# The third layer's MLP in two phases: an up half by seven products, activations through DRAM, a down half in two super-blocks

## The diff under test

The MLP of the third layer (`mlp2`) gets its own functions. The up half takes the first two pairs of weight units plainly. The other 14 pairs take seven products each, over sums of token halves and halves of the inner dimension (12 matmuls per product). For this the sums of the input are formed once, over the space of `H`, which is written to DRAM and read back later. The squared activations, already as the quarters and sums that the down half multiplies, are stored to DRAM by GpSimd's queue. The down half then runs as two super-blocks of 2048 hidden rows; each takes seven products over four steps, 24 matmuls for each step and 96 for each product. Its weights and activations come from DRAM by SyncE's queue, and VectorE forms all sums and low parts. In the last product the four token tiles complete one after the other, each with one add to `H`. Cut to its core (the final loops, the order of TensorE and the DMA orders whole):

```diff
+TWO_PHASE = ("mlp2",)
+PAIRS = D_FF // (2 * P)
+PLAIN = FB // 2
+HALF_K = KT // 2
+SUPER = PAIRS // 2
+STEPS_OF = 4
...
+            if name in TWO_PHASE:
+                for j in range(FB):
+                    up(w1, j * P)
+                    units[-1].spot = (name, 0, "u", j)
+                units.append(Unit([], two_phase=(name, w1, w2)))
+                return
...
+PAIR_ORDER = (1, 0) + tuple(range(PLAIN, PAIRS))
+RESULT_SLOT = {"12": 1, "S1": 3, "22": 4, "21": 5, "S2": 6, "S4": 7}
+STORED_AS = {"21": "1", "22": "2", "S4": "3", "12": "4", "S1": "5", "S2": "6", "11": "7"}
...
+def pe_up_product(k, pe, on, name, p, n):
+    bank = {"1": n % 3, "6": n % 3, "5": n % 3, "3": n % 3, "7": 3 + n % 2, "4": 3 + n % 2, "2": 5 + n % 2}[p]
+    freed = {"1": (k.taken, (name, "1", n)), "2": (k.folded, (name, "11", n)), "6": (k.taken, (name, "6", n)),
+             "5": (k.folded, (name, "22", n)), "7": (k.taken, (name, "7", n)), "4": (k.folded, (name, "21", n)),
+             "3": (k.relu_done, (name, "12", n))}[p]
+    on.wait_ge(*k.lo.at("op", name, p, n))
+    if p in ("3", "5", "6", "7"):
+        on.wait_ge(*k.lo.at("us", name, p))
+    k.banks.take(on, (name, p, n), freed, slot=bank)
+    w_hi, w_lo, u_hi, u_lo = (f(k, p, part) for f in (up_weight, up_rows) for part in range(2))
+    for j in range(HALF_K):
+        m = three_passes(pe, k.psum[:, bank, :], w_hi[:, j, :], w_lo[:, j, :], u_hi[:, j, :], u_lo[:, j, :],
+                         p in ("1", "2", "7") and j == 0, j == HALF_K - 1, read_between=True)
+    m.then_inc(*k.up_done.inc(name, p, n))
...
+CHAIN_BANKS, OTHER_BANKS = (1, 2, 5, 7), (0, 3, 4, 6)
+DOWN_ORDER = ("1", "7", "6", "5", "4", "3", "2") * 2
+DOWN_STEPS = len(DOWN_ORDER) * STEPS_OF
...
+def pe_down_product(k, pe, on, name, i):
+    p = DOWN_ORDER[i]
+    banks = CHAIN_BANKS if p in CHAIN else OTHER_BANKS
+    first, last = p in ("1", "2", "7"), i == len(DOWN_ORDER) - 1
+    def part(d, t):
+        g = STEPS_OF * i + d
+        on.wait_ge(*k.lo.at("act", name, g))
+        on.wait_ge(*k.lo.at("weight", name, g))
+        if d == 0:
+            k.banks.take(on, (name, "down", i, t), (k.h_added, (name, i, t)), slot=banks[t])
+        s = slice(t * P, (t + 1) * P)
+        a_hi, a_lo, w_hi, w_lo = (f(k, g, part) for f in (down_act, down_weight) for part in range(2))
+        for j in range(2):
+            m = three_passes(pe, k.psum[:, banks[t], :], a_hi[:, j, s], a_lo[:, j, s], w_hi[:, j, :], w_lo[:, j, :],
+                             first and (d, j) == (0, 0), (d, j) == (STEPS_OF - 1, 1), read_between=True)
+        return m
+    for d in range(2 if last else STEPS_OF):
+        for t in range(TPC):
+            m = part(d, t)
+            if d == STEPS_OF - 1:
+                m.then_inc(*k.down_done.inc(name, i, t))
+        if d < STEPS_OF - 1:
+            m.then_inc(*k.down_done.inc(name, "step", STEPS_OF * i + d))
+        else:
+            k.down_done.also(name, "step", STEPS_OF * i + d)
+    if last:
+        for t in range(TPC):
+            for d in range(2, STEPS_OF):
+                m = part(d, t)
+            m.then_inc(*k.down_done.inc(name, i, t))
...
+def pe_two_phase(k, pe, on, name, before):
+    stage = (name, 0)
+    ups = [mlp_unit(k, name, 0, "u", j) for j in range(FB)]
+    for i, c in up_order(0):
+        if (i, c) == (FB - 1, 0):
+            pe_boundary_rest(k, pe, on, before)
+        pe_up_tile(k, pe, on, stage, ups[i], i, c, before)
+        k.freed[ups[i].s] = k.up_done, (stage, i, c)
+    for p in ("1", "2", "7"):
+        pe_up_product(k, pe, on, name, p, PLAIN)
+    for n in range(PLAIN, PAIRS):
+        pe_up_product(k, pe, on, name, "6", n)
+        if n + 1 < PAIRS:
+            pe_up_product(k, pe, on, name, "1", n + 1)
+        pe_up_product(k, pe, on, name, "5", n)
+        if n + 1 < PAIRS:
+            pe_up_product(k, pe, on, name, "2", n + 1)
+            pe_up_product(k, pe, on, name, "7", n + 1)
+        pe_up_product(k, pe, on, name, "4", n)
+        pe_up_product(k, pe, on, name, "3", n)
+    for i in range(len(DOWN_ORDER)):
+        pe_down_product(k, pe, on, name, i)
...
+def dve_row_sums(k, dve, on, name, before):
+    v11, v12, v21, v22 = (k.stash[c, half] for c in range(NCH) for half in range(2))
+    on.wait_ge(*k.lo.now())
+    dve.tensor_tensor(v22[:], v21[:], v22[:], ALU.add).then_inc(*k.folded.inc(name, "rows", "5"))
+    on.wait_ge(*k.folded.now())
+    dve.tensor_tensor(v21[:], v11[:], v21[:], ALU.subtract).then_inc(*k.folded.inc(name, "rows", "7"))
+    on.wait_ge(*k.folded.now())
+    dve.tensor_tensor(v11[:], v22[:], v11[:], ALU.subtract).then_inc(*k.folded.inc(name, "rows", "6"))
+    on.wait_ge(*k.folded.now())
+    dve.tensor_tensor(v12[:], v12[:], v11[:], ALU.subtract).then_inc(*k.folded.inc(name, "rows", "3"))
...
+def dve_weight_sums(k, dve, on, name, n, first=True, rest=True):
+    b11, b12, b21, b22, t2 = (up_source(k, p, n) for p in ("1", "7", "2", "3", "6"))
+    if first:
+        on.wait_ge(*k.pair_in[n % 2].at(name, n))
+        on.wait_ge(*k.lo.at("op", name, "1", n))
+        dve.tensor_tensor(b11, b12, b11, ALU.subtract).then_inc(*k.folded.inc(name, "op", "5", n))
+        on.wait_ge(*k.folded.now())
+        dve.tensor_tensor(b12, b22, b12, ALU.subtract).then_inc(*k.folded.inc(name, "op", "7", n))
+    if rest:
+        if n == PLAIN:
+            on.wait_ge(*k.up_done.at((name, 0), 1, 1))
+        if n >= PLAIN + 2:
+            on.wait_ge(*k.lo.at("op", name, "6", n - 2))
+        on.wait_ge(*k.folded.now())
+        dve.tensor_tensor(t2, b22, b11, ALU.subtract).then_inc(*k.folded.inc(name, "op", "6", n))
+        on.wait_ge(*k.lo.at("op", name, "2", n))
+        on.wait_ge(*k.folded.now())
+        dve.tensor_tensor(b21, b21, t2, ALU.subtract).then_inc(*k.folded.inc(name, "op", "4", n))
...
+def dve_result_sums(k, dve, on, name, n):
+    c11, c12, c21, c22, s1, s2, s4 = (result(k, what, n) for what in ("11", "12", "21", "22", "S1", "S2", "S4"))
+    for what in ("11", "12", "21", "22"):
+        on.wait_ge(*k.squared.at(name, what, n))
+    wait_result_slot(k, on, name, "S1", n)
+    dve.tensor_tensor(s1, c11, c12, ALU.add).then_inc(*k.folded.inc(name, "S1", n))
+    on.wait_ge(*k.folded.now())
+    dve.tensor_tensor(c11, c21, c11, ALU.subtract).then_inc(*k.folded.inc(name, "S3", n))
+    wait_result_slot(k, on, name, "S2", n)
+    dve.tensor_tensor(s2, s1, c21, ALU.subtract).then_inc(*k.folded.inc(name, "S2", n))
+    on.wait_ge(*k.folded.now())
+    wait_result_slot(k, on, name, "S4", n)
+    dve.tensor_tensor(s4, c22, s2, ALU.subtract).then_inc(*k.folded.inc(name, "S4", n))
...
+def act_down_weight(k, act, on, name, i, d):
+    p, g, s = DOWN_ORDER[i], STEPS_OF * i + d, i // len(PRODUCTS)
+    if p in ("1", "2", "3"):
+        on.wait_ge(*(k.even_in if p == "1" else k.odd_in)[d].at(name, s))
+    else:
+        on.wait_ge(*k.folded.at(name, "down", s, p, d))
+    if g >= 2:
+        on.wait_ge(*k.down_done.at(name, "step", g - 2))
+    else:
+        for last in (("1", "2"), ("7", "6"))[g]:
+            on.wait_ge(*k.up_done.at(name, last, PAIRS - 1))
+    act_hi(k, act, on, down_weight(k, g, 0), down_source(k, p, d), "weight", name, g)
...
+DOWN_SUMS_AFTER = {(0, 2): (("57", 0),), (0, 3): (("57", 1),), (1, 1): (("57", 2),), (1, 2): (("57", 3),),
+                   (1, 3): (("6", 0), ("6", 1)), (2, 1): (("6", 2), ("6", 3)), (2, 3): (("4", 0), ("4", 1)),
+                   (3, 1): (("4", 2),), (3, 2): (("4", 3),)}
...
+def act_two_phase(k, act, on, name, before):
...
+    act_result(k, act, on, name, "12", PAIRS - 1)
+    act_down_act(k, act, on, name, 1)
+    for i in range(len(DOWN_ORDER)):
+        for d in range(STEPS_OF):
+            if (i, d) != (0, 0):
+                act_down_act(k, act, on, name, STEPS_OF * i + d + 1)
+                act_down_weight(k, act, on, name, i, d)
+            if i == FIRST_DONE + 1:
+                act_root(k, act, on, P, "final", d)
+                act_finish_rest(k, act, on, d)
+    for t in range(TPC, TT):
+        act_finish(k, act, on, t)
...
+def dve_two_phase(k, dve, on, name, before):
...
+    dve_result_sums(k, dve, on, name, PAIRS - 1)
+    for i in range(len(DOWN_ORDER)):
+        for d in range(STEPS_OF):
+            if i == FIRST_DONE + 1 and d:
+                dve_finish_measure(k, dve, on, d)
+            if (i, d) != (0, 0):
+                dve_down_act(k, dve, on, name, STEPS_OF * i + d + 1)
+                dve_down_weight(k, dve, on, name, i, d)
+            if d == 0 and i:
+                for t in range(TPC):
+                    dve_down_add(k, dve, on, name, i - 1, t)
+            if i == FIRST_DONE + 1:
+                if d == 0:
+                    dve_finish_measure(k, dve, on, d)
+                else:
+                    dve_finish_gain(k, dve, on, d - 1)
+                dve_scale(k, dve, on, P, True, "final", d)
+            if (i, d) == (FIRST_DONE + 2, 1):
+                dve_finish_gain(k, dve, on, TPC - 1)
```

(337 more changed lines are left out.)

122 lines of the change are left out of this document (107 added, 15 removed).

## What the kernel has to compute

```python
h = h + jnp.square(jax.nn.relu(u @ w_up)) @ w_down     # u: 1024 x 1024, w_up: 1024 x 4096, w_down: 4096 x 1024
out = _rmsnorm(h, final_norm_g)
```

## Baseline

| what | value |
|---|---|
| time, median of 3 runs | 3223.01 us (3220.61 to 3226.84) |
| span of the profiled execution (its own time is not listed apart) | 3215.0 us |
| TensorE (PE) busy | 3112.9 us, 97% of the span, 14583 matmuls |
| VectorE (DVE) busy | 2101.0 us, 65% |
| ScalarE (ACT) busy | 1281.8 us, 40% |
| GpSimd (POOL) busy | 913.5 us, 28% |
| chain of waits that ended last | PE 79%, DVE 10%, ACT 6%, issue 3%, DMA 1% |
| high part of a 128x1024 weight page (L635, ACT) | 1046 ns each |
| low part of the same (L640, DVE) | 1475 ns each |
| HBM traffic over the span | 217.64 MB read, 15.73 MB written, 73 GB/s |

### Profiler output for the unedited kernel

How to read it: one execution, slowest core, us unless ns; L and a number is a source line. 1 busy time by engine, 2 the same in 40 slices (tenths; PEclk the granted TensorE clock), 3 DMA queues, 4 the chain that set the end, 5 groups by cost and what they waited for, 6 DMA issues and landing times.

```text
span 3215.0 us, 36441 instructions
## 1 busy us (share of the span) xinstructions
PE 3112.9 (97%) x14583; PEld 2564.3 (80%) x14583; DVE 2101.0 (65%) x2720; ACT 1281.8 (40%) x1867; POOL 913.5 (28%) x479
## 2 busy tenths in 40 slices
PE   7999999999999999999999999998999999999997
PEld 3888888778888888778788888887887788888886
DVE  4726588577777776776766665556897565555555
ACT  4411487363333333443533333336146533333332
POOL 0101234244444442403433333422001032222210
PEclk9999999999999999999999999999999999999999
DMA  7426321312332332110111111111121011111111
GB/s 238 148 101 197 97 60 44 110 39 93 105 105 93 105 105 79 36 53 27 44 49 52 53 53 53 53 59 54 35 72 60 33 53 53 53 53 53 53 59 53
DMA packets 190483, 235.73 MB, mean 73 GB/s; under 512 B 9671, under 2 KB 149562, under 8 KB 190314
## 3 DMA queue, kind: packets, MB, share of 16 engines
q1 hardware_dynamic: 173338, 172.90, 17.2%
q10 hardware_dynamic: 8352, 30.41, 2.6%
q0 software_dynamic: 8624, 30.09, 2.5%
HBM read 217.64 MB, written 15.73 MB: 73 GB/s over the span
## 4 chain that ended last, share of the span: by engine, by line
PE 79%; DVE 10%; ACT 6%; issue 3%; DMA 1%; POOL 1%; SPq 0%; DVEq 0%; ACTq 0%; POOLq 0%
PE psum L629 25%; PE psum L631 24%; PE psum L630 24%; DVE page_r L640 2%; PE psum L1342 2%; DVE small L779 2%; ACT temp L960 1%; ACT page_r L635 1%; DVE U_lo L640 1%; ACT U_hi L635 1%; DMA page<-in_ada_w_dram 1%; DVE H L1622 1%; PE psum L1317 1%; PE psum L1318 1%; PE psum L825 1%
## 5 line engine op out<-in xcount | busy, mean ns | idle before, releaser
L629 PE MATMUL psum<-U_hi,page_r 128*128 128x512 f32 x2108 | 831.4, 394 | 23.9 <-DVE U_lo L640 9.2
L630 PE MATMUL psum<-U_lo,page_r 128*128 128x512 f32 x2108 | 823.6, 391 | 0.0
L631 PE MATMUL psum<-U_hi,page_r 128*128 128x512 f32 x2108 | 823.3, 391 | 0.0
L640 DVE TENSOR_TENSOR page_r<-page,page_r 128x1024 fp32r<-128x1024 f32 x231 | 339.5, 1475 | 336.6 <-ACT page_r L635 332.3
L629 PEld LDWEIGHTS psum<-U_hi,page_r 128*128 128x128 f32 x2108 | 397.3, 188 | 120.9 <-DVE U_lo L640 19.1
L635 ACT CAST page_r<-page 128x1024 fp32r<-128x1024 f32 x322 | 335.9, 1046 | 379.3 <-PE psum L631 96.1
L631 PEld LDWEIGHTS psum<-U_hi,page_r 128*128 128x128 f32 x2108 | 397.5, 189 | 83.9
L630 PEld LDWEIGHTS psum<-U_lo,page_r 128*128 128x128 f32 x2108 | 397.7, 189 | 79.7
L629 PE MATMUL psum<-page_r,act_page_r 128*128 128x512 f32 x1176 | 457.5, 389 | 0.0
L630 PE MATMUL psum<-page_r,act_page_r 128*128 128x512 f32 x1176 | 457.5, 389 | 0.0
L2391 ACT ACTIVATE temp<-psum 128x512 f32<-128x512 f32 x192 | 114.6, 597 | 855.3 <-PE psum L631 811.1
(11 more groups left out here) (334 smaller groups left out, 4313.4 us busy)
## 6 DMA issues: line engine op xcount, KB each, us to landing
page<-in_mlp_w_dram SPq DMA_DIRECT2D x128, 512.0 KB, 4.1
page<-in_ada_w_dram SPq DMA_DIRECT2D x48, 512.0 KB, 5.0
page<-in_w_in_dram SPq DMA_DIRECT2D x38, 512.0 KB, 4.1
page<-in_w_up_dram SPq DMA_DIRECT2D x32, 512.0 KB, 4.1
page<-in_w_down_dram SPq DMA_DIRECT2D x32, 512.0 KB, 4.1
ada_land<-in_ada_w_dram ACTq DMA_DIRECT2D x24, 512.0 KB, 4.6
sum_page<-in_ada_w_dram ACTq DMA_DIRECT2D x12, 512.0 KB, 5.5
act_page<-in_ada_w_dram ACTq DMA_DIRECT2D x12, 512.0 KB, 9.3
```

The source lines that it names most:

```text
L629: pe.matmul(out, l_hi, r_hi, start=start, stop=False, skip_group_check=read_between)
L630: pe.matmul(out, l_hi, r_lo, start=False, stop=False, skip_group_check=read_between)
L631: return pe.matmul(out, l_lo, r_hi, start=False, stop=stop, skip_group_check=read_between)
L640: return dve.tensor_tensor(lo, src, hi.bitcast(F32), ALU.subtract).then_inc(*k.lo.inc(*key))
```

## Forecast, written ahead of the run

The prediction took TensorE to bound the kernel (busy all 80 us mid-MLP). Its terms, -43 for matmuls, +4 up half, +13 seam, +6 end, summed to -20 us: 3203 us, range 3190 to 3219.

## Measured

About level: a run takes 0.40% more time than it did.

The changed kernel takes 3235.11 us (median of 4 runs, 3232.26 to 3237.33), the kernel before 3221.81 us beside it (4 runs). The ratio is 1.0040 with a 95% interval of 1.0028 to 1.0053: slower by 13 us, where 20 us faster was forecast.

The account below looks back on a forecast made before the run.

Parts of the forecast that it names:

- The matmuls removed: Whole MLP: 2904 matmuls become 2712; the 192 fewer, at 0.226 us each, save 43 us, all on the path.
- 4 us of idle TensorE: Up half: VectorE's sums, low parts and first pair's operands before the products, and waits within pairs, cost 4 us.
- The seam between the two halves: Start of down half: fourth step's weights wait behind fifth step's activations; 11 us idle, plus 2 us for VectorE's load.
- About 7 MB: SyncE's queue at up half's end, before fifth step's activations: at 300 to 390 GB/s they arrive some 24 us later.
- The tail: Kernel's end: four tiles queue on VectorE; last gain ends 14 us after TensorE, before about 8, so 6 us more.
- The way to the slower side: Half transfer rate at seam, VectorE pacing 56 down-half steps by 1 us: 25 + 25 us lost, about 3233 us; slower 0.11.

## Review

### Why the prediction was wrong

The main cause of the slower time is not the work but two places where TensorE waits for transfers. The larger miss is in the up half, which lost 28 us where 4 were forecast: a load of the next pair but one is released only by a late split of the present pair, lands 5 to 10 us later, and ScalarE and VectorE, which do the splits in order, stand meanwhile. With a third buffer for those loads alone the kernel took 3218.05 us instead of 3235.11, 17 us less, and was no longer slower than before (3221.32). The other is the seam to the down half, where the same kernel with its loads and splits reordered as well took 3203.43 us, another 15 us less.

Added up from the traces: 43 us fewer for the matmuls, then 28.1 us lost in the seven-product up half and 2.5 us just ahead of it, 27.3 us in the down half and 1.3 us at the end, less 2.6 us that the MLP had lost before the change. That is 13 us slower, as measured.

- The matmuls removed, 192 at 0.226 us, 43 us: right. Where no wait falls, 80 us of either new half hold about 355 matmuls, as before (354). With the third buffer and both orders changed, the kernel is 18 us faster than before, which is what the same sum gives with the 10.1 and 14.4 us that its trace still loses in the two halves. That its 3203.43 us equal the 3203 us forecast for the change is chance: the forecast had 4 and 13 us in these two places, and 6 us at the end.
- "4 us of idle TensorE" at the beginning of the products and within the pairs: this step failed. Over full pace (TensorE's time less its matmuls at 0.226 us each) the 14 pairs lost 28 us, beside a wait of 2.5 us ahead of them. The estimate went by VectorE's work, which leaves room (VectorE was busy 46 of 80 us), and left out the path through the buffers: split, release, load, split, in engines that work in order. It is the length of this loop, not anyone's busy time, that exceeded a pair's 19 us: the loads were issued 20.6 us apart, with a third buffer 19.0. The first pair alone was under-estimated too: with the third buffer, three waits of 2.5, 1.0 and 3.1 us and 7 us at the lower clock were left there, about 10 us in all (an estimate from that trace). The Trainium skill, "TensorE: Matmul & The Clock Gate", section "Architectural detail: the array is 16× 32×32, not 1× 128×128", calls ScalarE's and VectorE's queues strict FIFO. The trace agrees: at the seam the second step's weights had landed by 2867.7 us, yet ScalarE idled 6.41 us and split them at 2891.49, behind activations that landed at 2890.5; with the two splits exchanged it split them without a wait.
- The seam between the two halves, 11 us of idle TensorE and 2 for VectorE: right in kind, too small. The down half lost 27 us over full pace, of which two late waits of 2.2 and 1.0 us are not the seam's. The mechanism, activations ahead of due weights in ScalarE's order, acted not once but twice: the second step waited 8.2 us, the fourth 6.7. "About 7 MB" ahead of the fifth step's activations was the term that failed. They landed 31 us after the down half's start, not 24, although DMA ran at some 410 GB/s, faster than assumed; that is over 12 MB. SyncE's own list does come to 7 MB; the stores of GpSimd's queue and the backlog from before the seam were left out, and SyncE stood 10.4 us for some of those stores before it issued these activations at 2896.1 us. With the activations loaded first they landed after 23 us and the down half lost 18.5 us.
- The lower clock was left out of the sum. From within the two long waits at the seam on, the granted clock stood at its lower level, 1.2 GHz, and averaged 0.75 over the 40 us from 2880; part of these stretches was waiting anyway. TensorE worked 12 us at that level in the down half and 14 us in the up half, with matmuls starting 0.43 us apart instead of 0.226: about 6 us lost in each, an estimate, inside the 27 and 28.
- The tail, 6 us: right for VectorE (the last gain ends 14.1 us after TensorE, 7.7 before), but only 1.3 us of it reached the end, because GpSimd's closing drain took 1.5 us where it had taken 6.6.
- The way to the slower side, named as half the transfer rate and VectorE pacing every step of the down half, is not what happened: the rate was above the assumed one, and from 2920 to 3160 us TensorE was busy for all 240 us. Its time, 3233 us, lies within 2 us of the measured one by chance; nor does it follow from its own terms (25 + 25 us in place of the 13 give 3240).

How the rest of the seam's loss divides between the amount of data and its order stays open: putting the activations ahead of the residual and part of the odd weights gained 8.6 us, and then VectorE stood 6.9 us for the odd weights; with the splits' order changed as well 14.4 us are still lost in the down half, and no run had fewer bytes there.

### What to carry to other kernels

Removing matmuls from a full TensorE is worth their pace, if the path through each buffer (last reader, load, first reader) is shorter than the time between its uses; engines that are half idle do not show this, the wait for a landing in the middle of their order does. One more buffer in freed space repaired it here, for 17 us. Where a kernel changes phase, write down every byte that is due in the first steps, stores included, in the order of the queues, with what each queue waits for, and ask of each in-order engine what stands in front of the item that is due.

### What was not expected of the hardware

- One core's DMA engines held 393 GB/s on average for 52 us, loads from DRAM and stores to it together.
- The granted clock stood at its lower level, 1.2 GHz, not only after the two long waits of TensorE but also, for 3.4 us each, after waits of 2.5, 2.6, 1.8 and 3.4 us that ended between 2586 and 2773 us in the changed kernel's trace. Such a wait did not always do it: with the activations loaded first, the up half has the same waits of 1.8 us (2666) and 3.4 us (2769), and the clock stayed at its full level behind both.
- From the issue of the last store to the end of the span passed 10 us before (3205.0 to 3215.0) and 5 us after (3225.5 to 3230.5); it hid most of the longer tail. The difference is GpSimd's closing DRAIN, 6.6 us before and 1.5 us in the changed kernel and all four variants of it. What it does in the 6.6 us is not shown.
